# Decoder layer on eight cores: x laid out feature-major, and where the squares of x are summed

## Chip, cores and metric

The kernel runs on 8 cores of one Trainium2 chip, the same program on each; a core computes half of the tokens of one of the four sequences. The metric is the device time of the slowest core in microseconds. The kernel before takes 604.28 us (median of 3 runs, 604.03 to 604.31).

## The reference

One layer; batch 4, 2048 tokens, 16 meta tokens in front, model width 2048, in float32:

```python
hn = h * rsqrt(mean(h * h, axis=-1) + 1e-6) * pre_norm_w     # over the 2048 features of a token
z = hn @ w_in + b_in                                         # 2048 -> 5120
x_lru, g_lru, u_conf, g_conf = split(z)                      # 1024, 1024, 2048, 1024
xc = causal_depthwise_conv(x_lru, width 4)
y_lru = rg_lru(xc, ...) * silu(g_lru)                        # gates, linear recurrence over time
v = u_conf[:, :1024] * sigmoid(u_conf[:, 1024:])             # the GLU
v = silu(layer_norm(causal_depthwise_conv(v, width 31)))
y_conf = (v @ pw_w + pw_b) * silu(g_conf)
h = h + rms_norm(concat(y_lru, y_conf) @ w_out, post_norm_w)
```

What matters here is the first line: a sum of squares over the features of each token, a root, and a product with one factor for each token and one for each feature.

## The kernel before

A core owns 1024 tokens and recomputes what it needs of the 1024 tokens ahead of them for the recurrence; these, with 16 meta tokens, are 1040 "previous" tokens. The matmuls want the normalised input with features on partitions: `HNT` (own tokens, 16 blocks of 128 features, 8 groups of 4 + 128 columns, where the 4 are the tokens that the wide convolution needs from ahead) and `HNTP` (previous tokens).

x comes in 17 tiles with tokens on partitions (128 tokens x 2048 features, f32; tile 6 is the halo, 32 tokens; tiles 9 to 16 are the previous tokens). Of each tile ScalarE takes the sum of squares in one instruction (`squares`, L682) and the root (`root`, L686), VectorE the reciprocal (L941) and the product with both factors (`scale`, L945), TensorE turns it in 16 transposes (`transposes`, L337), and ScalarE and VectorE copy one half each from PSUM (`copy_t`, L695 and L954). The feature factor is spread over partitions at the start by four f32 matmuls (L420).

The GLU stage comes first. For each block j of 128 channels (j = 0 to 7) TensorE multiplies with two blocks of `w_in`: "ub" (then a sigmoid on ScalarE, `SG`) and "ua" (then a product on VectorE, `V`). While x lands, j = 0, 1 and 2 are worked on in pieces of 128 tokens, as soon as a tile is turned (`glu_part`); j = 3 to 7 in three pieces of 352 columns each (`ub3`, `ua3`). The tiles 9 to 16 are turned between these pieces. Then come, in this order, the recurrence branch with the wide convolution (this begins with the first matmul on 348 columns of `HNTP`), the layer norm, the pointwise and the output projection.

The order is written by hand, one program for each engine; an engine does its instructions in this order and waits at each for the semaphores named ahead of it. SyncE's queue carries x (`load_x`) and the GLU's result on its way through DRAM (`ship_v`, `fetch_v`); GpSimd's queue carries the weights (`load_win`, cast from f32 to bf16 on the way). Both gate their loads by what has landed, so that x and weights share the bandwidth: at most two loads of each are under way at the start.

In ScalarE's program a table of functions is loaded where the next function is not in the present one: Sqrt and Sigmoid have different tables.

## Time and profile before

| | |
|---|---|
| median of 3 runs | 604.28 us |
| profiled execution | 605.7 us |
| its span on the slowest core (core 1) | 604.2 us |
| spans of the cores | 599.4 to 604.2 us |
| TensorE busy | 574.4 us (95%) |
| VectorE, ScalarE busy | 339.9 us (56%), 295.3 us (49%) |
| chain that ended last, by engine | PE 85%, DMA 7%, issue 3%, DVE 2%, ACT 1% |
| GLU stage: first transpose to first matmul on 348 columns of `HNTP` | 15.2 to 166.8 us |

Of the page, the slices of 15.1 us each:

```profile
PE   4579999899999999999999999999999999999994
DVE  4266455451134496878787877848726705344443
PEclk9999999899999999999999999999999999999998
DMA  8999999974899454545444444299999404444551
```

A digit is the busy share of a slice in tenths. TensorE fills up within the first three slices and stays full to the end; the DMA engines are full in the first eight. In the rows that follow, "idle before" names what ended a wait.

### The profile page before, as it was taken

The page shows a single profiled execution, that of the slowest core. Times are in us where ns is not written, and L with a number is a line of the kernel's source. Part 1 is how long each engine was busy: PE and PEld are TensorE (multiplying, and loading weights), DVE is VectorE, ACT ScalarE, POOL GpSimd, SP SyncE. Part 2 cuts the span into 40 slices and gives each one's busy share as a digit, 9 for nine tenths or more (in the row PEclk, how much of TensorE's full clock was granted, in tenths as well). Part 3 has the DMA queues.
Part 4 walks back from the last instruction along what each step waited for, and adds up shares of the span by engine and source line. Part 5 has one row for each costly group of instructions (what it writes and reads, how often), then busy time and mean ns, then how long its engine had stood idle before and what let it go on. Part 6 is the DMA issues. An engine that isn't in the chain of part 4 may idle for free.

```text
span 604.2 us, 11008 instructions; the slowest of 8 cores (599.4 to 604.2 us)
## 1 busy us (share of the span) xinstructions
PE 574.4 (95%) x3872; PEld 328.3 (54%) x3872; DVE 339.9 (56%) x501; ACT 295.3 (49%) x451; POOL 85.7 (14%) x129
## 2 busy tenths in 40 slices
PE   4579999899999999999999999999999999999994
PEld 1568766566665555555555556544555444444442
DVE  4266455451134496878787877848726705344443
ACT  2349474652114657575767576626994004222211
POOL 1002000000101140413223131432210000000000
PEclk9999999899999999999999999999999999999998
DMA  8999999974899454545444444299999404444551
GB/s 183 231 234 237 220 237 226 235 134 88 136 180 155 87 92 86 93 81 93 80 80 79 80 78 79 37 143 170 171 170 182 177 1 140 139 140 142 171 173 73
DMA packets 30407, 83.57 MB, mean 138 GB/s; under 512 B 11249, under 2 KB 11377, under 8 KB 26993
## 3 DMA queue, kind: packets, MB, share of 16 engines
q0 software_dynamic: 11952, 43.52, 44.1%
q1 hardware_dynamic: 18402, 39.34, 22.4%
q8 instruction: 33, 0.54, 0.4%
q14 instruction: 20, 0.16, 0.1%
HBM read 115.82 MB, written 10.55 MB: 209 GB/s over the span
## 4 chain that ended last, share of the span: by engine, by line
PE 85%; DMA 7%; issue 3%; DVE 2%; ACT 1%; DVEq 0%; SPq 0%; ACTq 0%; POOLq 0%
PE ps L352 49%; PE ps L652 18%; PE ps L506 5%; PE ps L643 5%; DMA xs<-xp 3%; PE ps L533 3%; DMA win<-w_in_r 2%; PE ps L337 2%; DVE hnb L945 2%; DMA xs<-xo 1%; PE ps L520 1%; PE ps L516 1%; PE ps L602 1%; PE ps L590 1%; ACT jk L682 0%
## 5 line engine op out<-in xcount | busy, mean ns | idle before, releaser
L352 PE MATMUL ps<-hnt,win 128*128 128x512 bf16 (+3 forms) x1584 | 265.0, 323 | 7.4 <-ACT hnt L695 4.5
L352 PEld LDWEIGHTS ps<-hnt,win 128*128 128x128 bf16 x1584 | 136.8, 98 | 113.4 <-issue 8.3
L901 ACT ACTIVATE jk<-ps 128x512 bf16<-128x512 f32 x32 | 19.1, 596 | 107.7 <-PE ps L652 107.4
L352 PE MATMUL ps<-hntp,win 128*128 128x346 bf16 (+2 forms) x480 | 63.1, 283 | 0.4 <-issue 0.2
L652 PE MATMUL ps<-wout,yl 128*128 128x512 bf16 x256 | 60.0, 379 | 0.0
L652 PE MATMUL ps<-wout,yc 128*128 128x512 bf16 x256 | 60.0, 379 | 0.0
L352 PEld LDWEIGHTS ps<-hntp,win 128*128 128x128 bf16 x480 | 40.1, 97 | 20.7 <-issue 0.5
L1278 DVE TENSOR_TENSOR outt<-ps,npost 128x512 f32<-128x512 f32 x32 | 22.0, 690 | 45.3 <-ACT jk L901 44.9
L1310 POOL DMA_DIRECT2D win<-w_in_r x36 | 19.2, 534 | 190.9 <-PE ps L352 113.9
L682 ACT ACTIVATE jk<-xs 128x2048 bf16<-128x2048 f32 (+1 forms) x17 | 32.4, 1907 | 24.7 <-DMA xs<-xo 14.1
L652 PEld LDWEIGHTS ps<-wout,yl 128*128 128x128 bf16 x256 | 25.0, 98 | 30.2
L652 PEld LDWEIGHTS ps<-wout,yc 128*128 128x128 bf16 x256 | 25.0, 98 | 30.2
L945 DVE SCALAR_TENSOR_TENSOR hnb<-xs,vecs,npre 128x2048 bf16<-128x2048 f32 (+1 forms) x17 | 40.0, 2351 | 1.8
L1318 POOL CAST xcbp<-xmp 128x346 bf16<-128x346 f32 (+1 forms) x24 | 30.9, 1289 | 23.7 <-DVE xmp L1094 23.6
L506 PE MATMUL ps<-xl,dg__59 128*128 128x512 bf16 (+2 forms) x160 | 31.9, 338 | 0.0
L352 PE MATMUL ps<-hnt,wine 128*128 128x352 bf16 x192 | 30.3, 318 | 0.0
L337 PE MATMUL ps<-ident,hnb 128*128 128x128 bf16 (+1 forms) x272 | 19.9, 232 | 10.4 <-DVE hnb L945 7.4
L830 ACT ACTIVATE csq<-c 128x512 f32<-128x512 f32 x16 | 10.1, 630 | 39.3 <-DVE c L1160 39.3
L795 ACT ACTIVATE rp<-ps,vecs 128x346 f32<-128x346 f32 (+1 forms) x24 | 13.2, 549 | 30.1 <-DVE vecs L1123 16.2
L643 PE MATMUL ps<-st,pw 128*128 128x512 bf16 x128 | 27.8, 379 | 0.0
L877 ACT ACTIVATE sprime<-c,vecs 128x128 bf16<-128x128 f32 x64 | 25.5, 494 | 2.2 <-DVE c L1224 2.2
L337 PEld LDWEIGHTS ps<-ident,hnb 128*128 128x128 bf16 (+1 forms) x272 | 17.7, 106 | 14.3 <-issue 13.6
(132 smaller groups left out, 693.3 us busy)
## 6 DMA issues: line engine op xcount, KB each, us to landing
win<-w_in_r POOLq DMA_DIRECT2D x36, 512.0 KB, 8.2
dg<-taps POOLq DMA_DIRECT2D x16, 640.0 KB, 8.6
xs<-xo SPq DMA_DIRECT2D x8, 1024.0 KB, 12.2
xs<-xp SPq DMA_DIRECT2D x8, 1024.0 KB, 16.7
wout<-w_out POOLq DMA_DIRECT2D x16, 512.0 KB, 17.2
xe<-xo SPq DMA_DIRECT2D x8, 1024.0 KB, 6.4
out<-outt SPq DMA_DIRECT2D x32, 256.0 KB, 2.9
vd<-v SPq DMA_DIRECT2D x8, 264.0 KB, 10.3
```

Of the source, the lines that this page charges most:

```text
L337: ins = e.transpose(out=PST[TB + k // 8][:, k % 8, 0:n], in_=HNB[i % 3][0:n, k * 128:(k + 1) * 128], identity=ident[0:n, 0:n])
L352: ins = e.matmul(out, lhsT=WIN[win_slot(q)][:, k, :], rhs=rhs(k), start=(k == 0), stop=(k == KT - 1))
L506: ins = e.matmul(b[:, 0:n], lhsT=dg4[:, j * 4 + k, :], rhs=XL[j % 2][:, o + k:o + k + n], start=(k == 0), stop=(k == 3))
L643: ins = e.matmul(PSB[PW_BANK[m % 8]], lhsT=PW[ci][:, co * 128:(co + 1) * 128], rhs=ST[:, ci, 4 * hh:4 * hh + 4, :].rearrange("p a b -> p ( ...
L652: return e.matmul(PSB[(i % 2) * 4 + dsl], lhsT=y[:, cc % 8, i * 128:(i + 1) * 128], rhs=WOUT[cc][:, dsl * 512:(dsl + 1) * 512], start=(cc ...
L682: e.activation(out=JK[0:n, :], in_=XS[i % 4][0:n, :], func=AF.Square, accum_out=SQ[i]).then_inc(S.a_sq, 1)
L877: e.activation(out=SP_[:, g, :], in_=C[:, g, :], func=AF.Silu, bias=vcol("lnbP", g), scale=vcol("lnwP", g)).then_inc(S.a_s, 1)
L901: e.activation(out=JK2, in_=PSB[(i % 2) * 4 + dsl], func=AF.Square, accum_out=OSQ[i][:, dsl:dsl + 1]).then_inc(S.a_osq, 1)
L945: e.scalar_tensor_tensor(out=HNB[i % 3][0:n, :], in0=XS[i % 4][0:n, :], scalar=RS[i], in1=NPRE[0:n, :], op0=ALU.mult, op1=ALU.mult).then_i ...
L1278: e.tensor_tensor(out=OUTT[i % 2][:, sl], in0=PSB[(i % 2) * 4 + dsl], in1=NPOST[:, sl], op=ALU.mult).then_inc(S.v_on, 1)
L1310: e.dma_start(out=WIN[win_slot(q)], in_=win_d[WIN_COL[q]]).then_inc(d_win[win_slot(q)], 16)
L1318: e.tensor_copy(out=(XCBO if own else XCBP)[:, t0:t0 + n], in_=(XO if own else XP)[:, t0:t0 + n]).then_inc(S.p_xcb, 1)
```

## The change

x is laid out on the host with features on partitions (`xo_t`: 8 own tiles of 132 tokens, the 4 halo tokens of each group among them; `xp_t`: 4 tiles of 260 previous tokens), and each tile comes in two DMAs of 8 feature blocks. The transposes, the copies from PSUM, the halo tile with its matmuls and the spreading of the feature factor (which is a value per partition now) are gone. There are 12 tiles instead of 17.

The squares are now an elementwise instruction on ScalarE for each half tile (`SQ`, f32). The sum over 16 feature blocks and 128 partitions is made in one of two ways. For the own tiles 1, 2 and 3 (the second to the fourth) TensorE multiplies the squares with a matrix of 1/2048 in f32, 16 matmuls that accumulate. For the others VectorE first sums the 8 blocks of each half (`reduce`, a reduction whose inner step is one feature block, 528 bytes apart for own tiles and 1040 bytes for the others), and two f32 matmuls do the rest. The result stands in every partition; ScalarE makes rsqrt of it as Ln and Exp, and VectorE scales in 16 instructions (one for each feature block), released in fours (`v_hn`).

```diff
+PE_SUMS = (1, 2, 3)
+GLU_TILES = [(0, 3), (3, 3), (6, 2)]
...
-            def transposes(i):
...
+            def square_sums(i):
+                if i not in PE_SUMS:
+                    e.wait_ge(S.v_red, red_n(i, 1))
...
+                if i in PE_SUMS:
+                    for k in range(KT):
+                        if k % 8 == 0:
+                            e.wait_ge(S.a_sq, 2 * i + k // 8 + 1)
+                        ins = e.matmul(PSB[6 + i % 2][:, 0:n], lhsT=MEAN, rhs=SQ[i % 2][:, k, :], start=(k == 0),
+                                       stop=(k == KT - 1))
+                    ins.then_inc(S.t_ssq, 1)
+                    return
+                for s in range(2):
+                    ins = e.matmul(PSB[6 + i % 2][:, 0:n], lhsT=MEAN, rhs=SSQ[i % 2][:, s, 0:n], start=(s == 0),
+                                   stop=(s == 1))
...
+            def squares(i, s):
...
+                e.activation(out=sq_half(i, s), in_=x_tile(i)[:, 8 * s:8 * s + 8, :], func=AF.Square).then_inc(S.a_sq, 1)
+
+            def rsqrt(i):
...
+                e.wait_ge(S.t_ssq, i + 1)
...
+                e.activation(out=RS[i % 2][:, 0:n], in_=PSB[6 + i % 2][:, 0:n], func=AF.Ln,
+                             bias=vcol("eps")).then_inc(S.a_lnx, 1)
+                e.wait_ge(S.a_lnx, i + 1)
+                e.activation(out=RS[i % 2][:, 0:n], in_=RS[i % 2][:, 0:n], func=AF.Exp, scale=-0.5).then_inc(S.a_rs, 1)
...
+            def reduce(i, s):
+                n = tokens(i)
+                e.wait_ge(S.a_sq, 2 * i + s + 1)
...
+                e.tensor_reduce(out=SSQ[i % 2][:, s, 0:n], in_=sq_half(i, s).rearrange("p k n -> p n k"), axis=AX.X,
+                                op=ALU.add).then_inc(S.v_red, 1)
...
+            def scale(i, c):
+
+                n = tokens(i)
+                e.wait_ge(S.a_rs, i + 1)
+                for k in range(4 * c, 4 * c + 4):
+                    ins = e.scalar_tensor_tensor(out=normed(i, k), in0=x_tile(i)[:, k, :], scalar=vcol("npre", k),
+                                                 in1=RS[i % 2][:, 0:n], op0=ALU.mult, op1=ALU.mult)
+                ins.then_inc(S.v_hn, 1)
...
+            for j in range(3, 7):
                 glu3(j, 0)
-                copy_t(10 + 2 * (j - 3))
                 glu3(j, 1)
...
+                scale(5 + j, 0)
+                scale(5 + j, 1)
                 glu3(j, 2)
...
+                scale(5 + j, 2)
+                scale(5 + j, 3)
+                if j < 6:
+                    reduce(6 + j, 0)
+                    reduce(6 + j, 1)
```

The queues: `load_x` sends tile i when the first half of tile i - 1 has landed and, from tile 4 on, when the buffer's last tile is scaled; the tiles 8 and 9 wait for the scaling of the tiles 5 and 7. Weight block 0 is loaded when the first half of x tile 0 has landed (before: when the small vectors have), the blocks 6 and 7 when the tiles 6 and 7 have; the taps of the wide convolution wait for the last scaling.

TensorE's order in the middle of the GLU stage, before (`ps6` and `ps7` take the transposes of tile 5 from `hnb2`, the others are pieces of j = 0 and 1):

```order
L352 MATMUL ps5<-hnt_61,win1_64 128x128 [waits s_a_tr,s_v_tr,s_d_win1]
L352 MATMUL ps5<-hnt_61,win1_64 128x128 x15
L337 MATMUL ps6<-ident_44,hnb2_101 128x128 [waits s_v_hb,s_a_tr,s_v_tr]
L337 MATMUL ps6<-ident_44,hnb2_101 128x128 x7
L337 MATMUL ps7<-ident_44,hnb2_101 128x128 x8
L352 MATMUL ps0<-hnt_61,win2_65 128x128 [waits s_a_tr,s_v_tr,s_a_ub,s_d_win2]
```

and now, from the sum of tile 4 (`ssq0`) to that of tile 5 (`ssq1`) and behind it:

```order
L341 MATMUL ps6<-ssq0_103,mu_46 128x132 [waits s_v_red,s_a_lnx]
L341 MATMUL ps6<-ssq0_103,mu_46 128x132
L356 MATMUL ps1<-hnt_60,win1_63 128x132 [waits s_v_v,s_d_win1,s_v_hn]
L356 MATMUL ps1<-hnt_60,win1_63 128x132 x15
L356 MATMUL ps2<-hnt_60,win2_64 128x132 [waits s_a_ub,s_d_win2,s_v_hn]
L356 MATMUL ps2<-hnt_60,win2_64 128x132 x15
L356 MATMUL ps3<-hnt_60,win3_65 128x132 [waits s_v_v,s_d_win3,s_v_hn]
L356 MATMUL ps3<-hnt_60,win3_65 128x132 x15
L341 MATMUL ps7<-ssq1_104,mu_46 128x132 [waits s_v_red,s_a_lnx]
L341 MATMUL ps7<-ssq1_104,mu_46 128x132
L356 MATMUL ps5<-hnt_60,win5_67 128x396 [waits s_d_win5,s_v_hn]
```

Three pieces of 132 columns stand between the two sums, and the second sum waits for VectorE's reductions of tile 5 (`v_red`).

VectorE's order there, before (tile 4 copied and tile 5 scaled, then the first two GLU products):

```order
L954 COPY hnt_61<-ps7 128x8x128 [waits s_t_tr]
L941 RECIPROCAL vecs_43<-vecs_43 128x1 [waits s_a_sd]
L945 SCALAR_TENSOR_TENSOR hnb2_101<-xs1_96,vecs_43,npre_103 128x2048 [waits s_t_tr,s_v_rs]
L961 SCALAR_TENSOR_TENSOR v0_79<-ps1,vecs_43,sg0_76 128x4x128 [waits s_t_ua,s_a_ub]
L961 SCALAR_TENSOR_TENSOR v1_80<-ps3,vecs_43,sg1_77 128x4x128 [waits s_t_ua,s_a_ub]
```

and now (the reductions of tile 4, the two products, the end of scaling tile 4 from `xs0`, the reductions of tile 5, the product of j = 2, the start of scaling tile 5):

```order
L881 TENSOR_REDUCE ssq0_103<-sq0_99 128x132 [waits s_a_sq,s_t_ssq] x2
L906 SCALAR_TENSOR_TENSOR v0_77<-ps1,vecs_43,sg0_75 128x396 [waits s_t_ua,s_a_ub]
L906 SCALAR_TENSOR_TENSOR v1_78<-ps3,vecs_43,sg1_76 128x396 [waits s_t_ua,s_a_ub]
L897 SCALAR_TENSOR_TENSOR hnt_60<-xs0_93,vecs_43,rs0_105 128x132 [waits s_a_rs]
L897 SCALAR_TENSOR_TENSOR hnt_60<-xs0_93,vecs_43,rs0_105 128x132 x3
...
L881 TENSOR_REDUCE ssq1_104<-sq1_100 128x132 [waits s_a_sq,s_t_ssq] x2
L906 SCALAR_TENSOR_TENSOR v2_79<-ps5,vecs_43,sg0_75 128x396 [waits s_t_ua,s_a_ub]
L897 SCALAR_TENSOR_TENSOR hnt_60<-xs1_94,vecs_43,rs1_106 128x132 [waits s_a_rs]
```

The reductions of a tile stand behind the scaling of the tile before it. In the blocks j = 3 to 6 it is the same (tile 8 scaled from `xsp0`, then tile 9 reduced):

```order
L921 SCALAR_TENSOR_TENSOR v0_77<-ps5,vecs_43,sg1_76 128x352 [waits s_t_ua,s_a_ub,s_d_vd0]
L926 TENSOR_SCALAR v0_77<-v0_77,vecs_43 128x8x2 [waits s_v_v]
L897 SCALAR_TENSOR_TENSOR hntp_61<-xsp0_97,vecs_43,rs0_105 128x260 [waits s_a_rs]
L897 SCALAR_TENSOR_TENSOR hntp_61<-xsp0_97,vecs_43,rs0_105 128x260 x3
L897 SCALAR_TENSOR_TENSOR hntp_61<-xsp0_97,vecs_43,rs0_105 128x260 [waits s_a_rs]
L897 SCALAR_TENSOR_TENSOR hntp_61<-xsp0_97,vecs_43,rs0_105 128x260 x3
L881 TENSOR_REDUCE ssq1_104<-sqp0_101 128x260 [waits s_a_sq,s_t_ssq]
L881 TENSOR_REDUCE ssq1_104<-sqp1_102 128x260 [waits s_a_sq,s_t_ssq]
```

Half of tile 8's scaling and the reductions of tile 9 stand behind the last product of block j = 3 (`ps5`).

## Rows read from the trace of the kernel before

**Rows 1.** Stretches: start:end, length, each engine's busy us, granted clock, DMA share, GB/s
```profile
15.21:85.10 69.89, 58.25 (x784) 47.51 (x785) 36.25 (x49) 40.34 (x54) 6.45 (x13) 1.00 0.99 233
85.10:166.84 81.74, 79.61 (x598) 54.14 (x595) 30.86 (x50) 37.26 (x50) 6.25 (x12) 0.98 0.83 168
166.84:604.20 437.36, 429.42 (x2490) 224.10 (x2487) 265.53 (x383) 213.68 (x344) 71.16 (x97) 1.00 0.58 116
```

**Rows 2.** Timeline of TensorE: start us, busy us, line, out<-in, count, idle before
```profile
18.59 1.86 PE L352 MATMUL ps<-hnt,win 128*128 128x128 bf16 x16 [1.51 <-ACT hnt L695]
23.37 1.87 PE L352 MATMUL ps<-hnt,win 128*128 128x128 bf16 x16 [2.92 <-DMA win<-w_in_r]
...
50.46 1.05 PE L337 MATMUL ps<-ident,hnb 128*128 128x128 bf16 x16 [0.73 <-DVE hnb L945]
...
68.76 5.52 PE L352 MATMUL ps<-hnt,win 128*128 128x128 bf16 x96
74.12 0.63 PE L352 MATMUL ps<-hntp,win 128*128 128x32 bf16 x19
...
145.37 21.64 PE L352 MATMUL ps<-hnt,win 128*128 128x352 bf16 x144
166.84 7.22 PE L352 MATMUL ps<-hntp,win 128*128 128x348 bf16 x48
```

**Rows 3.** The same, f32 matmuls later in the program, and the matmul behind them
```profile
407.54 1.89 PE L543 MATMUL ps<-sums,rstd 128*128 128x256 f32 x8
409.27 2.97 PE L352 MATMUL ps<-hnt,win 128*128 128x512 bf16 x13
```

**Rows 4.** Weight loads, f32 and bf16: line, tiles, shape, count, busy us, mean ns, idle
```profile
L543 PEld LDWEIGHTS ps<-sums,rstd 128*128 128x128 f32 x8 | 1.5, 190 | 0.3
L533 PEld LDWEIGHTS ps<-vp,dg 128*128 128x128 bf16 x320 | 19.3, 98 | 2.7
```

**Rows 5.** Stretches around TensorE's idle time at 114.2 us (columns as Rows 1)
```profile
114.21:116.34 2.13, 0.00 (x1) 0.03 (x1) 2.13 (x4) 0.85 (x2) 0.00 (x0) 0.98 1.04 229
116.34:119.50 3.16, 3.16 (x22) 2.43 (x23) 1.10 (x3) 1.20 (x2) 0.00 (x0) 0.50 1.03 249
33.00:45.00 12.00, 9.07 (x127) 7.76 (x128) 6.95 (x9) 5.21 (x9) 0.53 (x1) 1.00 1.02 233
```

**Rows 6.** Groups of VectorE, by form (columns as Rows 4)
```profile
L945 DVE SCALAR_TENSOR_TENSOR hnb<-xs,vecs,npre 128x2048 bf16<-128x2048 f32 x16 | 37.6, 2351 | 1.7
L1136 DVE TENSOR_TENSOR yl<-io,yl 128x1024 bf16<-128x1024 f32 x8 | 16.0, 2000 | 0.2 <-DVE io L1129 0.2
L1109 DVE TENSOR_TENSOR io<-io,xmo 128x1024 f32<-128x1024 f32 x8 | 9.7, 1217 | 0.0
L972 DVE SCALAR_TENSOR_TENSOR v<-ps,vecs,sg 128x352 bf16<-128x352 f32 x15 | 8.7, 582 | 27.4 <-PE ps L352 26.6 <-ACT sg L711 0.6 <-issue 0.2
```

**Rows 7.** Timeline of VectorE: two short products back to back
```profile
2.57 0.29 DVE L920 SCALAR_TENSOR_TENSOR onesblk<-iota_g,iota_h 128x128 bf16<-128x128 f32 x1
2.78 0.28 DVE L922 SCALAR_TENSOR_TENSOR rstd<-iota_g,iota_h 128x128 f32<-128x128 f32 x1
```

**Rows 8.** Timeline of ScalarE: Ln and Exp on 128 columns
```profile
410.70 1.28 ACT L870 ACT_TABLE_LOAD   x1 [4.73 <-DVE msq L1210]
412.00 0.40 ACT L870 ACTIVATE msq<-msq,vecs 128x128 f32<-128x128 f32 x1
412.49 0.31 ACT L872 ACTIVATE rstd<-msq 128x128 f32<-128x128 f32 x1
```

**Rows 9.** Groups of ScalarE, by form (columns as Rows 4)
```profile
L682 ACT ACTIVATE jk<-xs 128x2048 bf16<-128x2048 f32 x16 | 30.5, 1908 | 24.7 <-DMA xs<-xo 14.1 <-DMA xs<-xp 10.5
L830 ACT ACTIVATE csq<-c 128x512 f32<-128x512 f32 x16 | 10.1, 630 | 39.3 <-DVE c L1160 39.3
```

**Rows 10.** Timeline of GpSimd's queue at the start: weight loads issued, and what released them
```profile
4.65 0.66 POOL L1310 DMA_DIRECT2D win<-w_in_r  x1 [3.13 <-DMA vecs<-vecs]
...
16.36 0.53 POOL L1310 DMA_DIRECT2D win<-w_in_r  x1 [6.34 <-DMA win<-w_in_r]
```

More of the change, by code:

```diff
@@ L721, in _ @@
-            e.wait_ge(S.v_one, 1)
-            e.activation(out=vcol("hin"), in_=vcol("one"), func=AF.Sqrt)
-            squares(0)
-            root(0)
-            for i in range(1, 6):
-                if i == 2:
-                    copy_t(1)
-                squares(i)
-                if i != 2:
-                    copy_t(i - 1)
-                root(i)
+            e.wait_ge(S.v_one, 1)
+            e.activation(out=vcol("hin"), in_=vcol("one"), func=AF.Ln)
+            for i in range(4):
+                squares(i, 0)
+                squares(i, 1)
+                rsqrt(i)
@@ L993, in _, with tile @@
-            for b in range(4):
-                e.wait_ge(S.t_np, b + 1)
-                e.tensor_copy(out=NPRE[:, 512 * b:512 * b + 512], in_=PSB[b]).then_inc(S.v_np, 1)
-            e.wait_ge(S.v_np, 4)
-            prep(0)
-            scale(0)
-            for i in range(1, 6):
-                if i == 2:
-                    copy_t(1)
-                prep(i)
-                if i != 2:
-                    copy_t(i - 1)
-                scale(i)
+            def tile(i):
+                if i not in PE_SUMS:
+                    reduce(i, 0)
+                    reduce(i, 1)
+                for c in range(4):
+                    scale(i, c)
@@ L1006, in _ @@
+            for c in range(4):
+                scale(0, c)
+            tile(1)
+            tile(2)
+            tile(3)
+            reduce(4, 0)
+            reduce(4, 1)
             glu(0, 0)
             glu(1, 0)
[L1008 to L1019 removed]
+            for c in range(4):
+                scale(4, c)
```

585 lines of the change are left out of this document (243 added, 342 removed).

## Prediction

> **What bounds the kernel now.** I read the stretches first, then the timeline of TensorE, then the groups of VectorE and ScalarE. Three stretches matter [rows 1]. From 166.84 us on TensorE is busy 429 of 437 us; the change touches nothing there, so this stretch should only be moved. From 85.10 to 166.84 it is busy 79.6 of 81.7 us. From 15.21 to 85.10 it is busy 58.3 of 69.9 us while the DMA engines are full (0.99): there it waits for weights and x, at first for the scaled tile and for weight block 1 [rows 2]. So the end of the GLU stage at 166.84 us is what the change can move, and all else follows it one to one. VectorE is busy 74 of the first 167 us (36.3 + 30.9 and the start); whether it stays out of the way is the question.
>
> **TensorE's own work hardly changes.** The transposes of a tile take 1.05 us with the end of the last one, 0.9 up to the next matmul [rows 2]; 15 tiles make 13.4 us, and what the low clock adds on some of them and the halo about 3.5: 17 us go. With them go 96 matmuls of 32 columns, 3 us. What comes: two f32 records for each instruction. Eight of 256 columns take from 407.54 to 409.27, 0.216 us each [rows 3], twice the time of a column plus a little; so 0.113 us for 132 and 0.22 for 260 columns. The tiles 1 to 3: 3 x 32 x 0.113 = 10.8 us. The five other own tiles, 4 records each: 0.45 us a tile, 2.3. The four previous ones: 0.88 us each, 3.5. Together 16.6 us. A piece of 128 columns (16 matmuls, 6 pieces from 68.76 to 74.12) takes 0.89 us [rows 2], that is 56 ns a matmul, one of 132 columns 0.92, of 264 columns 1.80, of 396 columns 2.68; the 48 pieces of j = 0 to 2 are 43.7 us. A piece of 352 columns (9 of them from 145.37 to 166.84) takes 2.386 us [rows 2], 71.6 us for j = 3 to 7, as before. Unknown in this is whether an f32 weight load, 190 ns in the trace [rows 4], hides behind 132 columns as it does behind 256. At worst a record takes 0.19 us and the three tiles 7.4 us more. I take 0.113, since bf16 loads of 98 ns [rows 4] hide behind matmuls 56 ns apart, and keep the other end for the range.
>
> **What a tile costs on its way now.** It was one chain of reductions on ScalarE; now ScalarE's rsqrt waits for TensorE's sum, and that for VectorE.
> - rsqrt: the table load starts only when the wait has ended, and from 410.70 to the end of Exp at 412.80 it is 2.1 us [rows 8]; 0.8 without the load. A sigmoid between two tiles costs the load.
> - scaling: two products of 128 columns start 0.21 us apart [rows 7]; 132 columns 0.215, 16 of them 3.4 us; 260 columns 0.35, 5.6 us. Before, 2.35 us [rows 6].
> - squares: 630 ns for 512 elements and 1908 for 2048 [rows 9] give about 1.0 us for 1056 and 1.9 for 2080; they have time.
> - reductions: no row shows a wide one. The ends are 1.04 ns and 1.81 ns an element. The first is what contiguous reads cost: (1217 - 150) / 1024 [rows 6]. The second is line 1136, a product that reads one f32 tile in steps of 8 elements, 32 bytes: 2000 ns for the same 1024, while another product of contiguous tiles takes 1217 [rows 6]. The reduction steps 528 or 1040 bytes with every element, so line 1136 is its nearest row and I take 1.81. A half of 1056 elements is then 1.98 us, a tile 4.0 us (contiguous 2.4); a half of 2080 is 3.8 us, a tile 7.7 us (contiguous 4.5).
>
> The row of line 1136 shows 0.78 ns more an element for a strided f32 read. The Trainium skill, "Advanced Engine Details and Errata", section SBUF Cachelines, says that SBUF delivers 16-byte lines and that an access which moves to a new line each time is slower; by that rule 528 bytes cost what 32 bytes do, and the sum would be the one below. The Trainium skill, "VectorE: DVE Perf Modes", section on Mode 1×, says that the basic mode gives one result a cycle whatever the stride; by that the first rival would hold.
>
> **The start, to the sum of tile 4.** Weight block 0 had landed at 16.36 us [rows 10] and block 1 at 23.37 [rows 2]. The load of block 0 is now released by half a tile of x instead of the small vectors, about 1 us later, against x packets half as long. I take 16 us for the first matmul. Then TensorE has 10.8 (f32) + 14.5 (16 pieces) + 0.45, 1.6 for the low clock at the start (below), and three waits. After the sum of tile 1: 0.8 + 3.4 + 0.25 for the last four matmuls, less 1.8 of work, 2.7. After tile 2 the same less 2.7, 1.8. After tile 3 the first sigmoid, behind two squares and a table load (0.8 + 2.0 + 1.3 + 0.6), less 2.7, 2.0. That ends at 50 us. Before, 18 pieces stood done at 50.46 [rows 2]; now it is 16, two pieces or 1.8 us behind.
>
> **Tiles 5 to 7.** Between the sums of tile 4 and 5 TensorE has three pieces, 2.8 us; the chain rsqrt 2.1 + scaling 3.4 + reductions 4.0 is 9.6 us. It waits 6.8 us. Between 5 and 6 it has 2.7 + 3.7 = 6.4 us; VectorE's product of j = 2 must come first and waits for the first of these, so the chain is 3.8 (that piece, partly at the low clock) + 0.7 (the product; 0.58 for 352 columns [rows 6]) + 3.4 + 4.0. With the low clock (below) TensorE waits 4.5 us. Between 6 and 7: 9.5 us against 6.4 and the low clock, 2.0 us.
> The clock: after 2.13 us of idle time the granted clock was 0.50 for the next 3.2 us (1.2 instead of 2.4 GHz) [rows 5]; that costs 1.6 us. Idle times of 1.5 us did not do it (clock 1.00 from 33 to 45 us) [rows 5]. Three waits here are as long or longer, 3 x 1.6 us less what lies in the next wait.
> Block j = 3 starts then at 50 + 30.6 + 13.3 (waits) + 4.8 = 98.7 us; before at 85.1. The 30.6 are the work left: the pieces of all groups (2.8 + 6.4 + 6.4 + 2.7 + 4.6 + 4.6 + 1.8) and three sums of 0.45.
>
> **Blocks 3 to 7.** They have 5 x 14.3 us and four sums of 0.88. The sum of tile 9 is due when j = 4 has run 7.2 us. VectorE, after the last product of j = 3, has that product and its fix (0.9), half a scaling (2.8) and the reductions (7.7): 11.4 us. TensorE waits 4.2 us, and 1.6 for the clock. The same in j = 5 and 6: 3 x 5.8 = 17.4 us. Half of the scaling waits for the sum, so nothing of it runs ahead. Loads: x tile 10 leaves at 118, lands some 8 us later, in time; the taps leave behind the last scaling at 181, needed ten us into the next stage.
> End of the stage: 98.7 + 71.6 + 3.5 + 17.4 = 191.2, before 166.8: 24.4 us later. The profiled execution was 605.7 us with a span of 604.2, so it would be 630.1; the median was 1.4 lower, 628.7. Some of the six low clocks (9.6 us) may fail to come: I say **628**.
>
> **Rivals.**
> (a) Strided reads are free. Then a tile's reductions are 2.4 and 4.5 us; the waits of the tiles 5 to 7 are 5.1, 2.9 and 0.4 us, j = 3 starts at 92.2, and the later waits are 1.05 us each without a low clock. End 92.2 + 71.6 + 3.5 + 3.2 = 170.5, 3.7 later: 608. For it speaks that no reduction is in the trace and that line 1136 reads two tiles; against it, that the stride is the only thing in which it differs from line 1109.
> (b) It gets faster: VectorE and ScalarE hide everything from tile 4 on. Then TensorE runs 50 + 30.6 + 75.1 = 155.7, 11 us earlier: 593. It needs a tile in under 6.4 us where scaling, rsqrt and a contiguous reduction alone are 7.9, and three pieces that cover it where there are 2.8 us. Only much shorter products and reductions, or an order in which I have misread a wait, would do that.
> (c) The f32 loads do not hide: 7.4 us on top of the forecast, 636. The 190 ns speak for it, the bf16 loads of 98 ns behind 56 ns matmuls in this trace against it.
> (d) The change saves nothing and costs nothing (waits are hidden by the full DMA engines): 604. In the first 50 us that is nearly so; later x and weights are there.
>
> **How the numbers follow.** Forecast 0.68; (a) 0.14; (b) 0.06; (c) 0.09; (d) 0.03. Without the low clocks the forecast is 619, with (c) 636; (a) is 608. The range of 608 to 637 leaves out (b), (d), and the lower half of (a). About 0.2% (1.2 us) can be told from no change. Faster 0.07, same 0.04, slower 0.89.
>
> **What would show it.** The group of the reductions: mean near 2.06 us for the own and 3.8 us for the others; at 1.2 and 2.2 it is (a). TensorE idle before its small f32 sums, released by the reductions: 5 to 7 us at tile 5, then 4 and 2, and about 4 in each of j = 4, 5 and 6. Granted clock 0.5 behind each. Records of the f32 sums 0.113 us apart. The stretch behind the stage 437 us as now. If the stage ends before 160 us, my chain for a tile is wrong.

## The result, and the profile after it

The changed kernel takes 649.35 us, the kernel before beside it 604.15 us: a ratio of 1.0749 (95% interval 1.073 to 1.0767), 7.5% slower. The forecast was 628 with a range of 608 to 637. The direction came, and so did the waits for VectorE; the size did not: 21 us are missing. A few executions of either kernel and of the versions below take far longer, with the cores of one die at a lower granted clock; the ratios leave them out, and where medians hold them the lowest time is given.

Read the stretches first, TensorE's first real matmul to the sum of tile 4, on to block j = 3, to the end of the GLU stage, and the rest (start:end, length, busy us and count of PE, PEld, DVE, ACT and POOL, then the granted clock, the DMA share and GB/s):

```profile
17.04:60.67 43.63, 34.80 (x273) 29.31 (x273) 20.15 (x61) 10.24 (x15) 2.64 (x5) 0.84 0.84 205
60.67:112.88 52.21, 35.69 (x433) 30.56 (x433) 36.67 (x78) 23.39 (x29) 1.58 (x3) 0.84 0.40 113
112.88:210.03 97.15, 82.13 (x499) 52.71 (x496) 60.51 (x95) 34.59 (x39) 8.47 (x16) 0.91 0.68 145
210.03:647.00 436.97, 428.42 (x2469) 224.08 (x2487) 265.67 (x383) 213.65 (x344) 71.14 (x97) 1.00 0.56 118
```

The last row answers to the last one of [rows 1]: 436.97 us against 437.36, only moved. The stage before it ends at 210.03 us and not at 166.84, 43.2 us later; that is the whole difference. The first three rows show both halves of the cause, TensorE not busy (34.8 of 43.6, 35.7 of 52.2, 82.1 of 97.2 us) and a granted clock of 0.84, 0.84 and 0.91 where it was 1.00 and 0.98 before.

TensorE's timeline in the stage, at the places of the forecast (start us, busy us, line, out<-in, shape, count, idle before and its releaser; where neighbours run into each other the start of the next row is their pace):

```profile
17.04 1.04 PE L356 MATMUL ps<-hnt,win 128*128 128x132 bf16 x8 [3.17 <-DMA win<-w_in_r]
...
19.75 4.84 PE L336 MATMUL ps<-sq,mu 128*128 128x132 f32 x32
24.43 1.08 PE L356 MATMUL ps<-hnt,win 128*128 128x132 bf16 x16
26.87 0.39 PE L356 MATMUL ps<-hnt,win 128*128 128x132 bf16 x4 [1.35 <-DVE hnt L897]
27.94 0.39 PE L356 MATMUL ps<-hnt,win 128*128 128x132 bf16 x4 [0.68 <-DVE hnt L897]
...
46.45 3.82 PE L336 MATMUL ps<-sq,mu 128*128 128x132 f32 x32
50.10 2.84 PE L356 MATMUL ps<-hnt,win 128*128 128x396 bf16 x16
55.40 5.43 PE L356 MATMUL ps<-hnt,win 128*128 128x132 bf16 x32 [2.46 <-ACT sg L682]
60.67 0.61 PE L341 MATMUL ps<-ssq,mu 128*128 128x132 f32 x4
...
71.98 1.22 PE L341 MATMUL ps<-ssq,mu 128*128 128x132 f32 x4 [7.94 <-DVE ssq L881]
86.65 1.22 PE L341 MATMUL ps<-ssq,mu 128*128 128x132 f32 x4 [5.42 <-DVE ssq L881]
98.59 0.69 PE L341 MATMUL ps<-ssq,mu 128*128 128x132 f32 x4 [3.16 <-DVE ssq L881]
...
140.26 2.07 PE L341 MATMUL ps<-ssq,mu 128*128 128x260 f32 x4 [4.86 <-DVE ssq L881]
163.19 2.07 PE L341 MATMUL ps<-ssq,mu 128*128 128x260 f32 x4 [5.30 <-DVE ssq L881]
186.15 2.07 PE L341 MATMUL ps<-ssq,mu 128*128 128x260 f32 x4 [4.86 <-DVE ssq L881]
```

Six waits for VectorE's reductions stand where they were forecast: 7.94, 5.42, 3.16, 4.86, 5.30 and 4.86 us, 31.5 in all (6.8, 4.5, 2.0 and three of 4.2 were said, 25.9). Behind five of them the four small matmuls take twice their time (1.22 and 2.07 us); behind the wait of 3.16 us they do not.

VectorE's groups in the first 210 us (busy us, mean ns of one, idle before and its releaser):

```profile
L897 DVE SCALAR_TENSOR_TENSOR hnt<-xs,vecs,rs 128x132 bf16<-128x132 f32 x128 | 34.8, 350 | 32.5 <-ACT rs L675 32.5
L881 DVE TENSOR_REDUCE ssq<-sqp 128x260 f32<-128x2080 f32 x8 | 30.2, 3811 | 0.0
L897 DVE SCALAR_TENSOR_TENSOR hntp<-xsp,vecs,rs 128x260 bf16<-128x260 f32 x64 | 26.2, 482 | 0.0
L881 DVE TENSOR_REDUCE ssq<-sq 128x132 f32<-128x1056 f32 x10 | 19.4, 1984 | 5.3 <-ACT sq L664 5.3
```

The reductions take 1984 and 3811 ns; 1.98 and 3.8 us were worked out from [rows 6]. The scalings take 350 and 482 ns. One tile's 16 scalings, in VectorE's timeline, are 4.36 us, not 3.4:

```profile
38.67 4.36 DVE L897 SCALAR_TENSOR_TENSOR hnt<-xs,vecs,rs 128x132 bf16<-128x132 f32 x16 [8.75 <-ACT rs L675]
```

So the sum of tile 4 ends at 61.1 us instead of 50, block j = 3 begins at 112.88 instead of 98.7, and the stage ends at 210.03 instead of 191.2: 18.8 us to explain, most of the 21. Two theories stood at first: the low clock costs more than was counted, or VectorE's part of a tile's chain is longer.

### The profile page after: what moved, and what is told of

Its sections match the earlier page's. It is cut to its first block, busy times and chain, and to the rows that moved or that the text cites. A ratio compares the mean times of both kernels' runs of the same rounds, so it can differ in the third digit from the quotient of the medians.

```text
span 647.0 us, 10708 instructions; the slowest of 8 cores (642.3 to 647.0 us)
## 1 busy us (share of the span) xinstructions
PE 582.3 (90%) x3671; PEld 337.6 (52%) x3692; DVE 390.8 (60%) x638; ACT 288.2 (45%) x434; POOL 85.7 (13%) x129
## 4 chain that ended last, share of the span: by engine, by line
PE 83%; DVE 9%; issue 4%; ACT 2%; DMA 1%; DVEq 0%; ACTq 0%
PE ps L356 47%; PE ps L629 17%; PE ps L485 4%; PE ps L620 4%; DVE ssq L881 4%; DVE hnt L897 4%; PE ps L512 3%; PE ps L336 2%; PE ps L341 2%; DVE hntp L897 1%; PE ps L499 1%; PE ps L495 1%; DMA xs<-xo_t 1%; PE ps L579 1%; PE ps L567 1%
## 5 line engine op out<-in xcount | busy, mean ns | idle before, releaser
L356 PE MATMUL ps<-hnt,win 128*128 128x512 bf16 (+4 forms) x1648 | 276.2, 325 | 12.0 <-DVE hnt L897 6.4
L356 PEld LDWEIGHTS ps<-hnt,win 128*128 128x128 bf16 x1648 | 146.7, 101 | 121.4 <-issue 18.4
L356 PE MATMUL ps<-hntp,win 128*128 128x346 bf16 (+1 forms) x384 | 60.0, 310 | 0.0
L897 DVE SCALAR_TENSOR_TENSOR hnt<-xs,vecs,rs 128x132 bf16<-128x132 f32 x128 | 34.8, 350 | 32.5 <-ACT rs L675 32.5
L341 PE MATMUL ps<-ssq,mu 128*128 128x132 f32 (+1 forms) x36 | 12.2, 483 | 44.2 <-DVE ssq L881 44.2
L356 PEld LDWEIGHTS ps<-hntp,win 128*128 128x128 bf16 x384 | 37.2, 98 | 20.2
L341 PEld LDWEIGHTS ps<-ssq,mu 128*128 128x128 f32 x36 | 8.2, 279 | 46.4 <-issue 45.6
L921 DVE SCALAR_TENSOR_TENSOR v<-ps,vecs,sg 128x352 bf16<-128x352 f32 x15 | 8.7, 583 | 36.3 <-PE ps L356 36.3
L485 PE MATMUL ps<-xl,dg__58 128*128 128x346 bf16 (+2 forms) x152 | 30.2, 336 | 0.4
L881 DVE TENSOR_REDUCE ssq<-sqp 128x260 f32<-128x2080 f32 x8 | 30.2, 3811 | 0.0
```

The source lines that it names most:

```text
L341: ins = e.matmul(PSB[6 + i % 2][:, 0:n], lhsT=MEAN, rhs=SSQ[i % 2][:, s, 0:n], start=(s == 0), stop=(s == 1))
L356: ins = e.matmul(out, lhsT=WIN[win_slot(q)][:, k, :], rhs=rhs(k), start=(k == 0), stop=(k == KT - 1))
L485: ins = e.matmul(b[:, 0:n], lhsT=dg4[:, j * 4 + k, :], rhs=XL[j % 2][:, o + k:o + k + n], start=(k == 0), stop=(k == 3))
L881: e.tensor_reduce(out=SSQ[i % 2][:, s, 0:n], in_=sq_half(i, s).rearrange("p k n -> p n k"), axis=AX.X, op=ALU.add).then_inc(S.v_red, 1)
L897: ins = e.scalar_tensor_tensor(out=normed(i, k), in0=x_tile(i)[:, k, :], scalar=vcol("npre", k), in1=RS[i % 2][:, 0:n], op0=ALU.mult, op1= ...
```

## The experiments

Times are medians unless said; "the stage ends" is the start of the first matmul on `hntp` in the profile (210.03 us in the changed kernel). It is read on the slowest core unless a core is named; the eight cores of the changed kernel end the stage between 205.34 and 210.03 us, so a core that is named is held against the same core there.

### What the reductions cost

**Contiguous reductions.** ScalarE writes the squares token by token, so VectorE reads them in a row.

```diff
+out = sq_half(i, s) if i in PE_SUMS else sq_by_token(i, s).rearrange("p n k -> p k n")
...
-in_=sq_half(i, s).rearrange("p k n -> p n k")
+in_=sq_by_token(i, s)
```

> For the tiles that VectorE sums, ScalarE writes the squares token by token, so that the reduction reads contiguously; everything else as in the changed kernel (649 us; its GLU stage ends at 210.0 us). Theory A (VectorE's strided reductions stand in the chain of each tile): the own reduction falls from 1.98 to about 1.2 us, the other from 3.81 to about 2.3, so the waits ahead of the small f32 sums lose 1.5 us at tiles 5, 6 and 7 and 3 us at tiles 9, 10 and 11, 14 us in all, and one or two low clocks with them: about 633 us. Rival R (the waits come from the hand-over between engines, the scaling and the low clock; a stride costs nothing): reductions as now and 649. What could spoil it: ScalarE's strided write, if its squares get longer than 1.07 us.

Measured: ratio 1.0579 (1.0488 to 1.0669), lowest time 638.82. The rows are of core 0, whose mean granted clock (0.975) is that of the changed kernel (0.970).

```profile
L887 DVE TENSOR_REDUCE ssq<-sqpn 128x260 f32<-128x2080 f32 x8 | 18.2, 2313 | 3.1 <-ACT sqpn L670 3.1
L887 DVE TENSOR_REDUCE ssq<-sqn 128x132 f32<-128x1056 f32 x10 | 12.1, 1247 | 6.2 <-ACT sqn L670 6.2
L670 ACT ACTIVATE sqpn<-xsp 128x2080 f32<-128x2080 f32 x8 | 32.0, 3997 | 0.3 <-DMA xsp<-xp_t 0.3
```

The reductions fall from 1984 to 1247 ns and from 3811 to 2313: 0.7 ns an element was the price of the stride. ScalarE pays a stride now, as its writes step 32 bytes: a square of 2080 elements takes 3997 ns and not 1924, which makes the sigmoid late (TensorE waits 4.54 us for it instead of 2.46). On core 0 the waits ahead of the sums fall to 6.48, 3.97, 1.18, 2.87, 3.32 and 2.08, and the stage ends at 194.23, 13.1 us earlier than on core 0 of the changed kernel (207.34).

**A short reduction.** The reduction runs over one of the 8 blocks; 7/8 of the squares of nine tiles are left out.

```diff
-in_=sq_half(i, s).rearrange("p k n -> p n k")
+in_=sq_half(i, s)[:, 0:1, :].rearrange("p k n -> p n k")
```

> The reductions read one block of eight, so 7/8 of the squares of nine tiles are left out; all waits and the order stay. Theory A: with reductions of 0.2 us the waits at tiles 9 to 11 go (15 us), those at 5 to 7 shrink by 3.8 us each (11 us), and four or five low clocks of 1.7 us with them (8 us): about 615 us; what then stays above the 604 of before is the slower first 60 us. Rival R: less than 10 us is gained, over 639.

Measured: 624.97, ratio 1.0298 (1.0268 to 1.0328). A reduction is 282 or 415 ns, the stage ends at 185.38. With reductions near nothing 24 us go and 18 stay. The tile 5 wait is still 4.56 us, tile 11 still has one of 5.35, in which ScalarE's squares wait for x, and the sum of tile 4 stands at 60.10 as before: in this kernel the first 60 us do not hang on the reductions.

**Reductions ahead of the scaling.** VectorE reduces tile i+1 before it scales tile i (in the blocks j = 3 to 5, before the second half of the scaling); ScalarE's order is turned to match. Of the edit, tile 5:

```diff
+            reduce(5, 0)
+            reduce(5, 1)
             for c in range(4):
                 scale(4, c)
-            reduce(5, 0)
-            reduce(5, 1)
```

> The same instructions in another order: VectorE reduces tiles 5, 6 and 7 ahead of scaling 4, 5 and 6 (ScalarE's squares ahead of the rsqrt before), and in blocks 3 to 6 ahead of the second half of the scaling. Theory A' (it is the place in the order, behind the scaling of the tile before, as much as the length): TensorE's waits ahead of sums 9 to 11 vanish, VectorE then has 8.9 us a tile against TensorE's 6.5 to 7 for tiles 4 to 7, so half of the waits there stays: about 622 us. Theory A'' (VectorE's total work is the bound, the place doesn't matter): 640 or more.

Measured: 633.71, ratio 1.0441 (1.0412 to 1.0469); the stage ends at 195.40. The waits of tiles 5, 6 and 7 shrink to 0.76, 0.90 and nothing. Tile 10 has the longest wait of all in exchange. TensorE's row:

```profile
148.06 2.07 PE L341 MATMUL ps<-ssq,mu 128*128 128x260 f32 x4 [8.55 <-DVE ssq L881]
```

ScalarE's timeline of the same kernel, a little earlier:

```profile
134.10 1.94 ACT L664 ACTIVATE sqp<-xsp 128x2080 f32<-128x2080 f32 x1 [6.49 <-DMA xsp<-xp_t]
139.12 1.94 ACT L664 ACTIVATE sqp<-xsp 128x2080 f32<-128x2080 f32 x1 [3.08 <-DMA xsp<-xp_t]
```

The squares wait for x. Its load (`xsp<-xp_t`) leaves only at 127.09 us, since it goes into the buffer of tile 8, whose scaling now ends at 127.0, behind the reductions of tile 9; from 120 to 125 and from 125 to 130 us the DMA engines are at 0.23 and 0.12. So the order gives 16 us back, and what it delays in exchange is the release of a buffer. What an order that frees the buffer in time would give, no run shows.

### What the scaling costs

**Scaling by a number.** The factor per partition becomes the number 1.0; the weights of the norm are left out of the result.

```diff
-scalar=vcol("npre", k)
+scalar=1.0
```

> The scaling takes the number 1.0 instead of a factor for each partition (the pre-norm weight is left out). Tests the term of my sum that came out as 4.36 us a tile instead of 3.4: with a number the spacing should be 0.21 us for 132 columns, as the two early products show, and the sum falls by 0.9 us at each of the seven own tiles in the chain and 0.5 at three others: about 641 us. If the fixed part comes from the second f32 operand or the many short instructions, it stays 0.27 us and 649.

Measured: ratio 1.0542 (1.0508 to 1.0577), lowest 639.4, 9 to 10 us less than the changed kernel; the stage ends at 200.83, 9.2 us earlier. VectorE's groups:

```profile
L897 DVE SCALAR_TENSOR_TENSOR hnt<-xs,rs 128x132 bf16<-128x132 f32 x128 | 27.1, 289 | 31.1 <-ACT rs L675 31.1
L897 DVE SCALAR_TENSOR_TENSOR hntp<-xsp,rs 128x260 bf16<-128x260 f32 x64 | 22.4, 423 | 0.0
```

Same operation, same shape, 60 ns less each, at both lengths, and there are 16 instructions to a tile. The sum of tile 4 comes 5.1 us earlier (55.58).

### What the clock costs

**Busy in the later waits.** TensorE runs thrown-away products of 352 columns ahead of the six sums, into the bank that the sum overwrites (so the wait for that bank stands ahead of them too).

```diff
+for _ in range({5: 46, 6: 30, 7: 18, 9: 28, 10: 28, 11: 28}.get(i, 0)):
+    e.matmul(PSB[6 + i % 2][:, 0:352], lhsT=ident, rhs=HNTF[:, 0, 0:352], start=True, stop=True)
```

> Ahead of the sums 5, 6, 7, 9, 10 and 11, where TensorE waits for the reductions, it does 18 to 46 matmuls of 352 columns on constants and finished columns, into the bank that the sum overwrites: 2.7 to 6.9 us of work that nobody uses. Theory L (the low clock behind each wait costs on its own): granted clock 1.0 where it is 0.5 now, five times 1.6 to 1.9 us: about 640 us. Rival: VectorE's chain sets the pace also behind the waits, so a faster TensorE only waits longer: 647 to 649; or the dummies overrun a wait and it gets slower.

Measured: 640.48 (lowest 639.68), ratio 1.0578 (1.056 to 1.0597), and the stage ends at 202.06. More work on TensorE makes the kernel 9 us faster: the granted clock is 1.00 from 61.8 us on, and 0.84 from 17 to 61 us as before. From the start of tile 4's sum to the end of the stage it takes 140.25 us instead of 149.36, 9.1 less.

**Busy in the first 60 us, badly placed.** Products of the identity, 128 columns, between the groups of the own tiles 1 to 3.

```diff
+if fresh and 1 <= i <= 3:
...
+    for _ in range((16 if i < 3 else 36) if c == 0 else 9):
+        e.matmul(PSB[6 + (i + 1) % 2][:, 0:128], lhsT=ident, rhs=ident, start=True, stop=True)
```

> The changed kernel, with products of the identity by itself (128 columns, thrown away) in TensorE's waits inside own tiles 1 to 3: 16 ahead of a tile's first group of matmuls, 36 for tile 3, and 9 ahead of each other group of four. Theory F: between 17 and 61 us the granted clock is 0.84 on average because TensorE stops for 0.5 to 1.4 us between its groups of four, and matmuls at about 0.7 take 5 us more than at 1.00. Then the sum of tile 4 comes at about 56 instead of 60.7, and the time is about 644. Rival G: the stretch is paced by VectorE's scaling and the clock only fills time in which TensorE would wait anyhow; then tile 4's sum stays within 1 us of 60.7 and the time within 2 us of 649.

Measured: 649.95, ratio 1.0733 (1.071 to 1.0756): nothing gained, as the rival said, though the clock reads 1.00 from 17 to 61 us. TensorE's timeline shows that this does not prove the rival:

```profile
52.25 2.17 PE L374 MATMUL ps<-ident 128*128 128x128 bf16 x36 [2.56 <-ACT sg L688]
54.26 0.39 PE L356 MATMUL ps<-hnt,win 128*128 128x132 bf16 x4
54.49 0.67 PE L374 MATMUL ps<-ident 128*128 128x128 bf16 x9
```

The sigmoid's wait ends 3.15 us earlier than in the changed kernel (52.25 against 55.40), and then 36 + 27 products, 3.5 us, run on TensorE's own path, while VectorE has tile 3 scaled at 52.3 us. And the first f32 sum, which has no products ahead of it, still takes 5.38 us. The sum of tile 4 is 1.3 us earlier (59.37); this was lost again in the chunk behind tile 7's wait, where the clock fell this time (0.72 from 96 to 101 us) and did not in the changed kernel.

**Busy in the first 60 us, in waits alone.** 40 products ahead of the first matmul, 16 and 9 in the tiles 1 and 2, 40 ahead of the sigmoid's wait.

```diff
+if fresh and i == 3:
...
+    for _ in range(40):
+        e.matmul(PSB[6][:, 0:128], lhsT=ident, rhs=ident, start=True, stop=True)
...
+if fresh and i == 0:
...
+    for _ in range(40):
+        e.matmul(PSB[7][:, 0:128], lhsT=ident, rhs=ident, start=True, stop=True)
...
```

> The first filling put thrown-away products behind the sigmoid wait of own tile 3, where the scaled tile was long there: 3.5 us on TensorE's own path. Here they stand only in waits: 40 ahead of the very first matmul, 16 and then 9 in tiles 1 and 2, 40 ahead of the wait for the sigmoid, none between the groups of tile 3. Theory F: the low clock between 17 and 61 us costs about 5 us (the filled kernel had its sigmoid wait end at 52.25 instead of 55.40, and its first f32 sum still took 5.5 us instead of 3.7); tile 4's sum at about 55.5, time about 644.5. Rival G: VectorE and ScalarE pace this stretch: tile 4's sum above 59, time within 2 us of 649.

Measured: 646.02, ratio 1.066 (1.0644 to 1.0676). The sum of tile 4 stands at 55.37 (55.5 was said), the stage ends at 206.36:

```profile
50.98 3.76 PE L356 MATMUL ps<-hnt,win 128*128 128x132 bf16 x32 [0.23 <-issue]
55.37 0.69 PE L341 MATMUL ps<-ssq,mu 128*128 128x132 f32 x4 [0.63 <-DVE ssq L895]
```

So the low clock of this stretch costs 5.3 us at tile 4; at the end of the stage 3.7 are left, since the later stretch, where nothing was filled, took 150.99 us this time and not 149.36. Why so much, when TensorE waits for VectorE in it anyway? In this stretch the work is one chain: the f32 sum of a tile, rsqrt on ScalarE, 16 scalings on VectorE, TensorE's last group, then the next sum. A slow sum (4.68 and 5.25 us against 3.65) delays all of it.

**Busy in both.** The edits of the first and of the third of these together, a count for each wait:

```diff
+for _ in range({5: 46, 6: 30, 7: 18, 9: 28, 10: 28, 11: 28}.get(i, 0)):
...
+if fresh and i == 3:
...
+    for _ in range(40):
...
```

> The fillings of both stretches together: in TensorE's waits of the first 61 us, and ahead of the sums of tiles 5, 6, 7, 9, 10 and 11. What is left of the slowdown is then not the clock. Theory: the two gains add up, 640.5 less 4.5 us: 636, with the end of the GLU stage at about 197.5. If they do not add, because VectorE's chain takes over, 639 to 640.5.

Measured: 634.99, ratio 1.0474 (1.0453 to 1.0495); the clock is 1.00 in all stretches and the stage ends at 195.33 (busy us of PE, clock, DMA share, GB/s):

```profile
17.00:61.00 44.00, 41.38 (x481) 1.00 0.90 212
61.00:113.00 52.00, 48.59 (x514) 1.00 0.53 131
113.00:210.00 97.00, 94.60 (x626) 1.00 0.79 156
```

And in TensorE's timeline the end of the stage:

```profile
195.33 7.22 PE L358 MATMUL ps<-hntp,win 128*128 128x348 bf16 x48
```

The times seem to more than add up, 3.3 and 8.9 us apart and 14.4 together. By stretches they just add: up to tile 4's sum (55.05) it is 5.6 us earlier than the changed kernel, and from there on it takes 140.28 us, 9.1 less, as with the later fillings alone. What each single filling seems to lack was lost in the stretch that it left alone (1.1 and 1.6 us). The clock costs the changed kernel 14.7 us of its stage.

**Both, and scaling by a number** (the weights of the norm are left out again). On top of the last:

```diff
-scalar=vcol("npre", k)
+scalar=1.0
```

> As the version with both fillings, and scaling by the number 1.0 instead of the vector of the norm's weights, which is left out of the result. The forecast without its low clocks was 619 with 16 scalings of 132 columns in 3.4 us; here one takes 0.207 us apart as the first experiment on it showed, 3.3 us. Theory: the prediction missed only by the clock and by the scaling; then this kernel's stage ends near 189 and the time is about 627 (618.5, and 1 us of later start, and up to 7 that the filling does not recover). If something else is missing in the sum, it stays above 630.

Measured: 627.96, ratio 1.0364 (1.0349 to 1.038); the stage ends at 187.92 (the row below), and a tile's scalings take 3.39 us, the 3.4 of the forecast. With clock and scaling taken away 8 us remain over the forecast's own sum without low clocks; they are split up below.

```profile
187.92 7.22 PE L358 MATMUL ps<-hntp,win 128*128 128x348 bf16 x48
```

### TensorE's f32 sums

**All own tiles but the first summed by TensorE**, and **all by reductions**:

```diff
-PE_SUMS = (1, 2, 3)
+PE_SUMS = (1, 2, 3, 4, 5, 6, 7)
...
```

```diff
-PE_SUMS = (1, 2, 3)
+PE_SUMS = ()
```

> TensorE sums the own tiles 4 to 7 in f32 as well, with no reductions of VectorE there. Adds 4 x 3.2 us of TensorE's work; takes away the waits of 7.9, 5.4 and 3.2 us and three low clocks, if theory A holds: 649 + 12.8 - 16.5 - 4 = about 641 us. If f32 sums cost more than their 0.113 us a record (weight loads not hidden), over 649.

> VectorE reduces the own tiles 1, 2 and 3 as well; no large f32 sum on TensorE. TensorE has 9.6 us less to do before tile 4, but a tile's chain there becomes rsqrt 1.2 + scaling 4.4 + reductions 3.9 = 9.5 us against 3.7 + 1.2 + 4.4 = 9.3 now: within 4 us of 649. If TensorE's f32 work is what costs the first 60 us, about 640.

No ratio can be given for either. What follows are the cores 4 to 7 of the profiled executions, with mean clocks of 0.96 to 0.98; in the changed kernel (0.96 to 0.97) these cores take 644.2 to 645.3 us. With seven f32 sums they take 635.7 to 639.5 us. Core 5 begins j = 3 at 105.21 and ends the stage at 202.57, where in the changed kernel the same core has 110.66 and 207.74: the waits of the tiles 5 to 7 are gone, and the sums, 3.6 us each, are in their place. With none they take 639.0 to 643.0 us; core 5 reaches tile 4's sum at 53.02 and ends the stage at 202.06, where it had 58.49 and 207.74.

So the mixture of the changed kernel comes out worse than either pure choice, by some 5 us of the stage, though without a verdict on the time. For the tiles 1 to 3 the expectation above had said that reductions would change nothing (within 4 us of 649) unless TensorE's f32 work was what cost the first 60 us (about 640), and it is the second that came. The 5.5 us gained at tile 4's sum are about what the fillings of this stretch gave (5.3 and 5.6), so the two need not be two costs: an f32 sum of 32 records runs slow with TensorE's clock, a reduction on VectorE (3.9 us a tile here too) does not. No run has both edits.

### bf16 squares, and what holds them

**Squares in bf16, all summed by TensorE**, no reductions.

```diff
-PE_SUMS = (1, 2, 3)
+PE_SUMS = tuple(range(12))
...
-        SQ = [place("sq%d" % i, (KT, 132), F32, yl0 + 33792 + i * 8448) for i in range(2)]
+        SQ = [place("sq%d" % i, (KT, 132), BF16, yl0 + 33792 + i * 8448) for i in range(2)]
...
```

> Squares written in bf16 and summed by TensorE alone for all twelve tiles, 16 bf16 matmuls each, no reductions; order as in the changed kernel. A sum costs 0.92 us for an own tile instead of 3.6 or 0.45, 1.8 for another. Theory A: all six waits for reductions and their low clocks go (31.5 + 8 us), the sums of tiles 1 to 3 lose 8 us, the others add 6: about 607 us. If something else than the sums of squares holds the stage (x or weights arriving, the scaling), over 625.

Measured: 608.24 (lowest 606.7), ratio 1.0039 (1.0022 to 1.0056); the stage ends at 169.37. 41 of the 45 us are gone. What stands out in TensorE's timeline is the wait for the first sigmoid:

```profile
46.53 5.90 PE L357 MATMUL ps<-hnt,win 128*128 128x132 bf16 x32 [5.04 <-ACT sg L690]
```

**The sigmoids first**; **the first weight block asked for at once** as well; **and TensorE kept busy** as well (16 and 9 products in the tiles 1 to 3).

```diff
+            sigmoid_b(0, 0)
+            sigmoid_b(1, 0)
             squares(4, 0)
             squares(4, 1)
-            sigmoid_b(0, 0)
-            sigmoid_b(1, 0)
...
-            e.wait_ge(S.d_x0a, 16)
```

and in TensorE's program of the last one:

```diff
+for _ in range(16 if c == 0 else 9):
+    e.matmul(PSB[6 + (i + 1) % 2][:, 0:128], lhsT=ident, rhs=ident, start=True, stop=True)
```

> The version with squares in bf16, all of them summed by TensorE (608.24), with one more edit: ScalarE computes the two sigmoids of unit 0 and 1 of the first pieces ahead of the squares of tile 4 and not behind them. Theory: TensorE's wait of 5.04 us at 46.5 us, which ends with ScalarE's write of the sigmoid, goes, less 1 us that tile 4's squares now come later: about 604. Rival: the squares of tile 4 then are late by what the sigmoids took, and the wait reappears at tile 4's sum: 607 to 608.

> As the version with the sigmoids first, and the first block of the input weights is asked for at once instead of behind the first half of x tile 0. Theory: TensorE's first matmul, which waits 5.3 us for that block with x tile 0 already laid out, starts 2 to 3 us earlier: about 601.5. Rival: the two transfers share the same 16 DMA engines, x tile 0 lands later by as much as the weights land earlier, and the time stays within 1 us of the version with the sigmoids first.

> As the version with the early weight block, with thrown-away products of the identity in TensorE's waits inside own tiles 1 to 3 (16 ahead of a tile, 9 ahead of each other group of four). Theory F: the granted clock between 17 and 61 us rises from 0.84 to above 0.95, and the time falls by another 2 to 4 us, to about 598. Rival G: VectorE's scaling paces this stretch and the time stays within 1 us of the version without them.

Measured: 605.67, ratio 1.0003 (0.9983 to 1.0023); 606.65, 1.0033 (1.0015 to 1.005); 607.98, 1.0042 (1.0022 to 1.0063). The first is level with the kernel before, and neither of the other edits helps. TensorE's timeline of the version with the sigmoids first:

```profile
142.36 1.89 PE L337 MATMUL ps<-sqp,meanb 128*128 128x260 bf16 x8 [4.83 <-ACT sqp L670]
```

And ScalarE's:

```profile
133.54 1.94 ACT L670 ACTIVATE sqp<-xsp 128x2080 bf16<-128x2080 f32 x1 [8.80 <-DMA xsp<-xp_t]
140.28 1.94 ACT L670 ACTIVATE sqp<-xsp 128x2080 bf16<-128x2080 f32 x1 [2.94 <-DMA xsp<-xp_t]
```

The wait of 5.04 us for the sigmoid is gone and block j = 3 begins at 81.0 us, 4 us earlier than in the kernel before (85.1). Then x of tile 11 lands too late, the squares wait for it, and TensorE waits 4.83 us. With the weight block earlier, j = 3 begins at 86.79 and that wait is 0.50 us; both end the stage at nearly the same time (167.12 and 166.20, before 166.84). What comes early at the front is given back to the transfers: the DMA engines are at 0.93, 1.03, 0.89 and 1.05 in the four stretches of the first from 62 to 145 us. None of these versions beats the kernel before.

The wait of 4.83 us is that of the slowest core. Of the other seven in the same execution four have none ahead of this sum and three have 0.83, 1.62 and 2.10 us; they end the stage between 157.07 and 163.39 us, and take 594.4 to 600.7 us in all, where the cores of the kernel before take 599.4 to 604.2. So most cores are faster than before, and the time, which is that of the slowest, does not show it. Why x of tile 11 comes so late on one core, no run shows.

## Why the prediction was wrong by 21 us

By its steps, with the ends of the stage as the measure: 191.2 was said and 210.03 came, 18.8 us. The other 2.5 are in roundings and in the profiled executions: the forecast took 1.4 off for the median and 0.7 to a round number, and the changed kernel's profiled execution was 0.7 below its median where that of before was 1.4 above.

Two steps failed, the price of one scaling and the low clock ahead of tile 4; the rest is spread over many small terms.

- **The stretch behind the stage**: only moved, as said (436.97 us).
- **Reductions by a stride**: right, 1984 and 3811 ns. Rival (a), strided reads free, falls: by it the waits would have been 5.1, 2.9 and 0.4 us, and they are 7.94, 5.42 and 3.16. The Trainium skill, "Advanced Engine Details and Errata", section SBUF Cachelines, says that an access to another 16-byte line each time pays a penalty; the runs agree, with 1984 ns strided and 1247 in a row for the same 1056 elements.
- **f32 matmuls**: right where the clock is full. From 46.45 to 50.10 us 32 records take 3.65 us, 0.114 us each; 0.113 was taken. The f32 weight loads hide, so rival (c) falls.
- **The table load, and rsqrt of 2.1 us**: as said.
- **The places of the six waits**: all six, each 0.7 to 1.2 us longer than said, which the terms below hold.
- **The scaling: mis-sized, 7.4 us.** The step "132 columns 0.215, 16 of them 3.4 us; 260 columns 0.35, 5.6 us" took its price from two instructions that take a number [rows 7]. The kernel's scaling takes a factor per partition. The nearer row stood in [rows 6]: the product of L972 has such a factor, and 582 ns for 352 columns less 352 x 1.04 leaves 216 ns fixed, where [rows 7] leave 0.29 us - 128 x 1.04 = 157 ns. 216 + 132 x 1.04 is 353 ns; 350 were measured. The Trainium skill, "VectorE: DVE Perf Modes", section The TRN2 errata, says that an instruction reading SBUF pays a fixed extra time, whatever its length; the runs agree that there is such a part, 213 ns for the scaling (350 - 132 x 1.04) and 152 for the one with a number (289 - 132 x 1.04); that it comes of reading SBUF they do not show, as L972, which has 216, reads PSUM too. Between the runs with full clock the scaling is 195.33 - 187.92 = 7.4 us of the stage.
- **The low clock: mis-sized, 3.5 us.** Seven times 1.6 us, 11.2, were counted. 210.03 - 195.33 = 14.7 us it is. The six later ones were right in sum: 9.6 said, 9.1 measured (149.36 - 140.28). The step "1.6 for the low clock at the start (below)" failed: the clock was 0.84 over the whole stretch from 17 to 61 us, and it cost 5.6 us up to tile 4's sum. The prediction had from [rows 5] that "idle times of 1.5 us did not do it", and read that as a rule. Here no wait from the first tile's matmuls to 52 us is longer than 1.35 us, and the clock was 0.71 from 26.87 to 31.20 and 0.66 to 37.50 us:

```profile
26.87:31.20 4.33, 2.51 (x23) 0.71 0.92 181
31.20:37.50 6.30, 6.30 (x45) 0.66 1.02 246
```

The second row is TensorE at work without a break, through the f32 sum of tile 2, and it gets two thirds of the clock (columns: PE busy, clock, DMA share, GB/s). Ahead of this, the clock column does not show it at all (columns as in the table of stretches):

```profile
17.04:24.60 7.56, 6.88 (x51) 6.38 (x52) 2.18 (x9) 0.00 (x0) 1.05 (x2) 1.00 1.00 240
```

It reads 1.00, and yet the first eight matmuls take 1.04 us and the f32 sum 4.68; with products ahead of the first matmul the same sum takes 3.65. There the pace of the matmuls is the evidence, not the column. Of the later low clocks five cost between 1.5 and 2.7 us of TensorE's own time, some of it inside the next wait (at 140.26, 2.07 instead of 1.04 us for the four small matmuls, and 8.61 instead of 7.32 us for the 48 behind them), and the one behind tile 7 did not come.
- **The rest, 7.9 us**, is what the last experiment still has over the forecast without low clocks (187.92 against 191.2 - 11.2 = 180.0). There its first matmul was at 17.95, not 16 (2.0; 17.04 in the changed kernel, by the landing of weight block 0). From there to the end of tile 4's sum it takes 34.4 us against 32.4 (2.0): from the end of each of the three f32 sums to the last group that needs it the chain is 0.5 to 0.7 us longer than summed, and the sum had nothing for the hand-overs between the engines (1.14 to 1.20 us from the end of an f32 sum to the first scaling, where 0.8 was counted). To j = 3 it takes 46.1 us: 29.3 of pieces and 1.4 of sums as summed, and 15.3 of waits against 13.3 (2.2 with a rounding). Most of this is in the last of them, 3.49 us, said to be 2.0 because a low clock was to run meanwhile. From there 89.45 us against 87.7 (1.7): the three waits come to 13.35 us against 12.6, and one unit at 133.54 us takes 8.00 us instead of 7.16 at a granted clock of 0.89, so a little of the clock is still in it. Some of this can be the filling itself, which overshoots a wait by tenths.

Together: 7.4 + 3.5 + 7.9 = 18.8. The range was drawn too narrow on the upper side. It held no term for the scaling, which was priced from one row with one end, and none for a clock low outside the long waits. The two stand in one chain with TensorE's own sums, so each went to the end of the stage nearly whole.

Rival (b), a faster kernel, and rival (d), no difference, were off by their conditions: the waits are not hidden. In the first 61 us the DMA engines are busy 0.84 instead of 0.99, and in the next stretch 0.40: the transfers no longer bound the stage, they starve behind the chain. In the bf16 version with the sigmoids first they bound it again on the slowest core, and that is where it meets the kernel before.
